# Dilated attention heads of a macaron decoder layer: from dense key tiles to classes of positions modulo 4

## The chip, the cores and the metric

One Trainium2 chip, 8 cores. The batch of 16 sequences is split over the cores, two sequences to each, and the cores share nothing. The metric is the device time of the slowest core in microseconds. Engines are named as in the profile: PE is TensorE (PEld its weight load), DVE is VectorE, ACT is ScalarE, POOL is GpSimd, SP is SyncE.

## The reference

One decoder layer over x (16 sequences of 2048 positions, width 1024). The first and third step are SwiGLU feed-forward networks (FFN) of hidden width 2816, the second is attention, each with a norm ahead and a norm behind:

```
x = x + 1/2 * post1(SwiGLU_1(pre1(x)))
x = x +       post2(W_out [DiffAttn(4 heads) ; DilatedAttn(8 heads)])
x = x + 1/2 * post3(SwiGLU_2(pre3(x)))
```

The part that is changed is the dilated attention. Each of its 8 heads (width 64) mixes three patterns of (window, dilation); query t attends in each to t, t-d, t-2d, ..., t-window:

```
DIL_PATTERNS = ((128, 1), (512, 4), (2048, 16))
for window, dil in DIL_PATTERNS:
    o, lse = dilated_pattern(q, k, v, slopes, window, dil)
w = softmax(stack(lses))          # weights by the softmax denominators
o = sum(w[i] * outs[i])
```

Weighting by denominators means that the three patterns can share one numerator and one denominator: a key that lies in two patterns counts twice. Both kernels use that: they take exp of the scores, multiply by a mask of counts (0 to 3), and divide the sum of the weighted values by the sum of the weights.

## The kernel before, in words

Activations lie transposed (features on partitions, 512 positions to a tile, 4 tiles to a sequence). Two streams of matmuls are woven into one order on PE when the program is built. `ffn_stream` has 8 jobs, each an FFN over two tiles of one sequence: jobs 0 to 3 are the first FFN of sequences 0, 0, 1, 1, jobs 4 to 7 the second. A job has 704 gate and up matmuls (L863) and 352 down matmuls (L742 with operands hT, wsl), all of 512 columns. `attn_stream` does the attention of sequence 0 beside jobs 2 and 3, and that of sequence 1 beside jobs 4 and 5. It has 8 units of two heads. Units 0 to 3 are differential heads (L1100, L1123), 4 to 7 dilated ones. Each unit projects q and k (L959) and V (L980) of a tile, copies them (L968, L972, L992) and runs its jobs. Behind unit 7 comes the out-projection, 4 tiles of 64 matmuls (L742 with operands xnf, qk: these buffers are used again, for the mixed heads and for W_out), with a norm behind it. Its weights are loaded into the place of q and k once unit 7 is done.

The place where one stream hands over to the next is called a seam here. Seam 1: the FFN job 4 needs the out-projection of sequence 0 with its post-norm (DVE L711 and L713, 8 pairs to a tile) and the pre-norm of job 4 (DVE L669, 8 to a tile) for tiles 0 and 1. Seam 2 is the same for sequence 1 and job 6.

The order is set by a planner that simulates costs at build time: of the streams that can go on it takes the one with the lower place. The place of the FFN is its matmul time done, in units of F1 = 457 us; that of attention runs linearly in its own matmul time, so that a sequence's attention, worth A1 us, ends at 0.8 of a unit. Where a stream would have to wait for a semaphore, the other goes on if it has matmuls. The hardware queues then run in that order, with semaphores; nothing is reordered on the chip.

A dilated job before is (Q, m, kt): 512 queries of tile Q, head m, 128 keys of block kt. Scores are one matmul of 68 rows (64 features, 4 rows that carry the position bias) by 512 columns, or 384, 256, 128 on the diagonal (`dil_a`, L1136). Then come an exp on ACT (L1141) and the mask on DVE (L1144, L1149). The values are up to 4 matmuls with the weights P as the stationary operand and V (64 columns and a column of ones) as the moving one, 65 columns each (`dil_b`, L1159). The result has queries on partitions and the denominator as column 64, so the epilogue takes a reciprocal of 4 numbers per partition and one multiplication (L1086, L1087), and `tail` transposes back (L1027).

Of the kernel before, what the change touches and what calls it, by code (L numbers as in the profile page):

```python
# [1317 lines left out]
```

How the kernel before makes its waits and increments, by code:

```python
    def _wait(self, eng, tokens):  # L97
        need = {}
        for t in tokens:
            if t is None:
                continue
            k, v = t
            if v > need.get(k, 0):
                need[k] = v
        for k, v in need.items():
            if self.seen[eng].get(k, 0) >= v:
                continue
            self.seen[eng][k] = v
            sem = self.sems[k]
            self.q[eng].append(lambda e, sem=sem, v=v: e.wait_ge(sem, v))
# [14 lines left out]
    def op(self, eng, fn, reads=(), writes=(), inc=True, t=None):  # L125
        self.te[eng] = self._start(eng, eng, reads, writes) + (OP_US[eng] if t is None else t)
        self._mark(eng, self.te[eng] + HOP, reads, writes)
        self._wait(eng, self._deps(eng, reads, writes))
        if inc:
            self.cnt[eng] += 1
            sem = self.sems[eng]
            self.q[eng].append(lambda e, fn=fn, sem=sem: fn(e).then_inc(sem, 1))
            tok = (eng, self.cnt[eng])
        else:
            self.q[eng].append(lambda e, fn=fn: fn(e))
            tok = (eng, self.cnt[eng] + 1)
        for b in writes:
            b.w = tok
            b.r = {}
        for b in reads:
            if tok[1] > b.r.get(eng, 0):
                b.r[eng] = tok[1]
        return tok
# [1 line left out]
    def dma(self, eng, out, in_, reads=(), writes=(), track=None):  # L145
# [10 lines left out]
        sem = self.sems[key]  # L156
        self.q[eng].append(lambda e, out=out, in_=in_, sem=sem:
                           e.dma_start(out=out, in_=in_).then_inc(sem, 16))
        tok = (key, val)
```

## Time and profile before

| | |
|---|---|
| time, median of 3 runs | 2976.43 us (2972.21 to 2977.8) |
| profiled execution, span of the slowest core (core 1) | 2980.6 us |
| spans of the eight cores in it | 2952.6 to 2980.6 us |
| PE busy | 2807.8 us, 94% of the span |
| DVE, ACT, POOL busy | 1641.0, 1469.9, 768.1 us |

The page gives no other time of the profiled execution than its span, which is 4.2 us (0.14%) above the median of the runs. Matmuls overlap in the pipeline, so the mean length of one in the tables is more than what it adds: a 512-column matmul lasts 383 ns, but 465 of them pass in 100 us. What a matmul adds is called its cadence here, and is read from the starts of neighbouring rows of the timeline.

### The profile page before, as it was taken

To read this page: it belongs to the slowest core of one execution; us is meant where nothing else is said; L and a number is where in the kernel's file an instruction comes from. 1 tells how busy PE (TensorE), PEld (TensorE's weight loads), DVE (VectorE), ACT (ScalarE), POOL (GpSimd) and SP (SyncE) were. 2 spreads that over 40 slices of the span, in tenths; PEclk is the share of its full clock that TensorE was granted. 3 is DMA by queue.
4 is the path that set the end of the run, shared out by engine and by line. 5 is a ranking of instruction groups with operands and counts; after the bars stand their busy time and mean duration, and the time that the engine had idled before them with its cause. 6 is when DMAs were issued, how large, how long until landed. Compare 5 with 4: busy or idle time off the path is not lost.

```text
span 2980.6 us, 59260 instructions; the slowest of 8 cores (2952.6 to 2980.6 us)
## 1 busy us (share of the span) xinstructions
PE 2807.8 (94%) x18494; PEld 1465.8 (49%) x18494; DVE 1641.0 (55%) x3054; ACT 1469.9 (49%) x2644; POOL 768.1 (26%) x1028
## 2 busy tenths in 40 slices
PE   6999989999999889999989999999999999999997
PEld 2444434445666545554434466665555443444443
DVE  4340751556755566665767666557766585542523
ACT  2313422346566767774543366677777453113112
POOL 1313423341111121003752101111000474123123
PEclk9999999999999999999999999999999999999998
DMA  7888886585533454125986514224312598545636
GB/s 143 174 157 197 227 187 199 143 233 133 132 107 85 97 124 103 47 66 136 262 255 177 157 45 125 71 62 108 80 49 65 139 274 225 172 160 147 171 98 177
DMA packets 185166, 425.14 MB, mean 143 GB/s; under 512 B 24512, under 2 KB 42176, under 8 KB 184256
## 3 DMA queue, kind: packets, MB, share of 16 engines
q0 software_dynamic: 64704, 218.67, 31.5%
q1 hardware_dynamic: 78016, 136.08, 16.1%
q10 hardware_dynamic: 42144, 66.60, 6.4%
q8 instruction: 160, 2.62, 0.4%
q14 instruction: 142, 1.16, 0.1%
HBM read 399.50 MB, written 99.09 MB: 167 GB/s over the span
## 4 chain that ended last, share of the span: by engine, by line
PE 76%; DVE 7%; DMA 6%; issue 5%; ACT 4%; POOL 1%; ACTq 0%; SPq 0%; DVEq 0%; POOLq 0%
PE ps L863 35%; PE ps L742 17%; PE ps L959 6%; PE ps L1123 4%; PE ps L1100 4%; PE ps L1136 4%; PE ps L980 3%; PE ps L1159 2%; DVE xr L713 2%; DMA qk<-c_aug 2%; DVE xnf L711 1%; DMA wsl<-wd_s 1%; DMA xnf<-xT 1%; DMA xr<-x_s 1%; POOL rst L560 1%
## 5 line engine op out<-in xcount | busy, mean ns | idle before, releaser
L863 PE MATMUL ps<-xnh,wsl 128*128 128x512 bf16 x5632 | 1321.6, 383 | 43.3 <-DVE sg L872 12.1
L863 PEld LDWEIGHTS ps<-xnh,wsl 128*128 128x128 bf16 x5632 | 541.2, 98 | 654.6 <-issue 86.5
L742 PE MATMUL ps<-hT,wsl 128*128 128x512 bf16 x2816 | 659.9, 383 | 20.6 <-DMA wsl<-wd_s 10.8
L872 DVE SCALAR_TENSOR_TENSOR sg<-sg,ps 128x512 f32<-128x512 f32 x352 | 239.5, 686 | 519.5 <-ACT sg L870 491.8
L870 ACT ACTIVATE sg<-ps 128x512 f32<-128x512 f32 x352 | 208.4, 597 | 532.3 <-PE ps L863 477.5
L560 POOL TENSOR_TENSOR rst<-rst,sq 128x512 f32<-128x512 f32 x276 | 341.1, 1244 | 396.6 <-ACT sq L558 391.9
L742 PEld LDWEIGHTS ps<-hT,wsl 128*128 128x128 bf16 x2816 | 271.5, 98 | 326.9 <-issue 38.4
L1108 ACT ACTIVATE Pt<-ps 128x512 bf16<-128x512 f32 x576 | 307.1, 578 | 204.7 <-PE ps L1100 154.4
L158 POOL DMA_DIRECT2D wsl<-wgu_s x286 | 155.7, 545 | 945.4 <-PE ps L863 514.7
L1141 ACT ACTIVATE Pt<-ps 128x512 bf16<-128x512 f32 (+3 forms) x640 | 311.9, 536 | 103.5 <-PE ps L1136 46.4
L959 PE MATMUL ps<-xnf,winw 128*128 128x512 bf16 x1024 | 294.7, 379 | 10.3 <-ACT qk L972 2.9
L877 DVE SCALAR_TENSOR_TENSOR hT<-sg,ps 128x512 bf16<-128x512 f32 x352 | 238.5, 684 | 117.2 <-PE ps L863 115.8
L158 POOL DMA_DIRECT2D wsl<-wd_s x232 | 126.5, 546 | 511.7 <-PE ps L742 161.5
L1123 PE MATMUL ps<-Vt,Pt 128*128 128x129 bf16 x2176 | 223.3, 219 | 5.1 <-DVE o L1068 2.1
L1136 PE MATMUL ps<-qk 68*128 68x512 bf16 (+3 forms) x640 | 217.0, 349 | 7.5 <-ACT Pt L1141 7.0
L1100 PE MATMUL ps<-qk 68*128 68x256 bf16 (+1 forms) x1152 | 213.4, 266 | 7.5 <-ACT Pt L1108 6.1
L1149 DVE TENSOR_TENSOR Pt<-Pt,masks 128x512 bf16<-128x512 bf16 x384 | 158.7, 427 | 93.4 <-ACT Pt L1141 86.0
L1123 PEld LDWEIGHTS ps<-Vt,Pt 128*128 128x128 bf16 x2176 | 163.5, 97 | 92.3 <-issue 29.3
L1159 PEld LDWEIGHTS ps<-Vt,Pt 128*128 128x128 bf16 x2176 | 138.2, 98 | 110.2 <-issue 13.7
L1159 PE MATMUL ps<-Vt,Pt 128*128 128x65 bf16 x2176 | 170.5, 194 | 1.7 <-DVE Vt L955 0.4
L980 PE MATMUL ps<-winw,xnf 128*128 128x128 bf16 x2048 | 154.0, 219 | 4.2 <-DVE qk L968 1.8
L968 DVE CAST qk<-ps 64x512 bf16<-64x512 f32 x128 | 87.9, 687 | 125.2 <-DMA qk<-c_aug 71.1
(83 smaller groups left out, 2474.8 us busy)
## 6 DMA issues: line engine op xcount, KB each, us to landing
wsl<-wd_s POOLq DMA_DIRECT2D x232, 352.0 KB, 4.4
wsl<-wgu_s POOLq DMA_DIRECT2D x286, 256.0 KB, 4.2
xr<-x_s SPq DMA_DIRECT2D x256, 256.0 KB, 6.5
xr<-xT SPq DMA_DIRECT2D x112, 256.0 KB, 8.0
x_s<-xr ACTq DMA_DIRECT2D x112, 256.0 KB, 5.7
wsl<-wgu POOLq DMA_DIRECT2D x66, 256.0 KB, 6.8
outT<-xr ACTq DMA_DIRECT2D x64, 256.0 KB, 4.5
winw<-win POOLq DMA_DIRECT2D x48, 256.0 KB, 4.5
```

What stands on the lines that cost most here:

```text
L158: e.dma_start(out=out, in_=in_).then_inc(sem, 16))
L560: S.op(POOL, lambda e: e.tensor_tensor(rst[ri][:], rst[ri][:], sq[si][:], ALU.add), reads=[B_rst[ri], B_sq[si]], writes=[B_rst[ri]])
L742: S.op(PE, lambda e, k=k, w_fn=w_fn, pb=pb: e.matmul(ps[pb][:], w_fn(k), rhs(k), start=(k == 0), stop=(k == nk - 1)), reads=w_bufs + [rhs_ ...
L863: S.op(PE, lambda e, wi=wi, pb=pb, kc=kc, tl=tl: e.matmul(ps[pb][:], wsl[wi][:, kc * 128:(kc + 1) * 128], xnh[:, kc, tl * TT:(tl + 1) * TT ...
L959: S.op(PE, lambda e, kc=kc, w=w, pb=pb: e.matmul(ps[pb][:], winw[:, w, kc * 128:(kc + 1) * 128], xnf[:, tt, kc, :], start=(kc == 0), stop= ...
L980: S.op(PE, lambda e, kc=kc, tq=tq: e.matmul(ps[pb][:, tq * 128:(tq + 1) * 128], xnf[:, tt, kc, tq * 128:(tq + 1) * 128], winw[:, 2, kc * 1 ...
L1100: S.op(PE, lambda e, m=m: e.matmul(ps[pb][:, m * 256 + c0:m * 256 + 256], qk[0:68, 2 + m, kt * 128:(kt + 1) * 128], qk[0:68, m, q0 + c0:q0 ...
L1108: S.op(ACT, lambda e: e.activation(pv, sv, AF.Exp, bias=bimm, scale=SCALE), reads=[B_ps[pb]], writes=[B_Pt[pi]])
L1123: S.op(PE, lambda e, m=m, uq=uq: e.matmul(ps[ACC[m]][:, uq * 129:uq * 129 + 129], Pt[pi][:, m * 256 + uq * 128:m * 256 + uq * 128 + 128], ...
L1136: S.op(PE, lambda e: e.matmul(ps[pb][:, c0:TT], qk[0:68, 2 + m, kt * 128:(kt + 1) * 128], qk[0:68, m, Q * TT + c0:(Q + 1) * TT], start=Tru ...
L1141: S.op(ACT, lambda e: e.activation(Pt[pi][:, c0:TT], ps[pb][:, c0:TT], AF.Exp, bias=bimm, scale=SCALE), reads=[B_ps[pb]], writes=[B_Pt[pi] ...
L1159: S.op(PE, lambda e, uq=uq: e.matmul(ps[ACC[m]][:, uq * 65:uq * 65 + 65], Pt[pi][:, uq * 128:(uq + 1) * 128], Vt[:, kt, 65 * m:65 * m + 65 ...
```

## The change

The dilated heads no longer visit all 128-key blocks densely. The queries of a tile are stored by their class modulo 4 (4 classes of 128), and the jobs are:

- Far and own blocks (Q, m, b), b = 0 to Q: for each class r, the 128 queries of class r against the 128 keys of class r of tile b (patterns of dilation 4 and 16). That is 4 matmuls of 128 columns, whose stationary keys are read with a step of 4 positions.
- Local jobs (Q, m, -2) and (Q, m, -1): the window of 128 with dilation 1, as matmuls of 256 and 128 columns against the 4 key blocks of the tile and the last one of the tile before.

The score columns of a unit fall from 34,816 (80 jobs) to 18,176 (36 jobs). In the value product V, beside 64 columns of ones, is now the stationary operand and P the moving one, so that the output comes transposed (features on partitions), with the denominator repeated in 64 rows. The tail's transposes go for the dilated units. The epilogue now is, per block of two heads: two ACT copies of 64x512 that bring the denominators together, four DVE reciprocals of 128x128, two DVE multiplications, and the store. The two accumulators are held until it is over (`held.add("acc")`), and the first value job of the next block waits for that.

V is needed in two orders: by position (V1, a ring of 3 tiles) and by class (V2). `spread_v` makes the second from the first through DRAM, with 2 DMAs out and 2 back per tile on SP's queue, each of 512 rows of 128 bytes. V2 lies in the place of Otok and o0, which the differential units use, so `take_over` waits for their last tail. The position rows (c_aug) grow from 4 to 8. A1 goes from 462.5 to 404.3.

```
-                S.op(PE, lambda e: e.matmul(
-                    ps[pb][:, c0:TT], qk[0:68, 2 + m, kt * 128:(kt + 1) * 128], qk[0:68, m, Q * TT + c0:(Q + 1) * TT],
+                for i, (c, kt, r0, j0, w) in enumerate(todo):
+                    if b >= 0:
+                        rows = 72 if b == Q else 68
+                        n, lhs = 128, qk[0:rows, 2 + m, b * TT + i:(b + 1) * TT:4]
+                        rhs, out = qk[0:rows, m, Q * TT + r0:Q * TT + r0 + 128], ps[pb][:, c:c + 128]
+                    else:
+                        n, lhs = 4 * w, qk[0:68, 2 + m, kt * 128:kt * 128 + 128]
...
-                        ps[ACC[m]][:, uq * 65:uq * 65 + 65], Pt[pi][:, uq * 128:(uq + 1) * 128],
-                        Vt[:, kt, 65 * m:65 * m + 65], start=(kt == 0 and uq == 0), stop=(kt == 4 * Q + uq),
+                        n, lhs, vb = 128, V2[:, kt, 64 * m:64 * m + 128], B_V2[b]
+                        rhs, out = Pt[pi][:, c:c + 128], ps[ACC[m]][:, r0:r0 + 128]
...
+                if last and m == 1:
+                    held.add("acc")
+                    drv.spawn(dil_epilogue(u, Q))
...
+            def spread_v(u, tt):
+                n = 4 * u + tt
+                v1, p = 4 * (n % 3), n % 2
+                yield ("t", lambda: B_V1[n % 3].tw)
+                for m in range(2):
+                    S.dma(SP, v_d[p, m].rearrange("(c q) d -> q c d", c=4), V1[:, v1:v1 + 4, 128 * m:128 * m + 64],
...
+                for m in range(2):
+                    S.dma(SP, V2[:, 4 * tt:4 * tt + 4, 128 * m:128 * m + 64],
+                          v_d[p, m].rearrange("(j r) d -> j r d", r=4),
...
+                for m in range(2):
+                    S.op(ACT, lambda e, m=m: e.activation(lb[64 * m:64 * m + 64, :], A[m][64 - 64 * m:128 - 64 * m, :], AF.Identity),
+                for c in range(4):
+                    yield from idle(DVE, 1.0)
+                    S.op(DVE, lambda e, c=c: e.reciprocal(lb[:, 128 * c:128 * c + 128], lb[:, 128 * c:128 * c + 128]),
+                         reads=[B_lb], writes=[B_lb], t=1.2)
+                for m in range(2):
+                    rows = slice(64 * m, 64 * m + 64)
+                    S.op(DVE, lambda e, m=m, rows=rows: e.tensor_tensor(
+                        mst[rows, p, :].rearrange("p (j r) -> p r j", r=4),
...
+                        if not isd and jb in (heads[jb[0]][0][0], heads[jb[0]][1][0]):
+                            yield ("w", lambda: "acc" not in held)
+                        if not isd and jb[2] >= 0:
+                            yield ("w", lambda: (u, jb[2]) in spread)
...
-        A1 = 462.5
+        A1 = 404.3
```

The first place is PE's queue inside a dilated unit. Before (unit 7 of sequence 0, a piece of tile 3), scores of 512 columns (L1136) and four value matmuls of 65 columns (L1159) alternate, with two FFN matmuls (L863) here and there:

```order
L1159 MATMUL ps<-Vt,Pt 128x65
L1136 MATMUL ps<-qk 128x512
L863 MATMUL ps<-xnh,wsl 128x512 x2
L1159 MATMUL ps<-Vt,Pt 128x65 x4
L1136 MATMUL ps<-qk 128x512
L1159 MATMUL ps<-Vt,Pt 128x65 x4
L1136 MATMUL ps<-qk 128x512
L1159 MATMUL ps<-Vt,Pt 128x65 x4
```

Now (unit 7 of sequence 0, where tile 1 passes to tile 2; scores are L1212, values L1257 with oo for V2 and Vt for V1, the q and k projection L976, the down matmuls L753 with hT, wsl):

```order
L1257 MATMUL ps<-Pt,oo 128x128 x4
L1212 MATMUL ps<-qk 128x256 x2
L976 MATMUL ps<-xnf,winw 128x512 x2
L753 MATMUL ps<-hT,wsl 128x512 x44
L1257 MATMUL ps<-Pt,oo 128x128 x4
L1212 MATMUL ps<-qk 128x256
L1212 MATMUL ps<-qk 128x128 x2
L976 MATMUL ps<-xnf,winw 128x512 x2
L1257 MATMUL ps<-Pt,oo 128x128 x4
L1212 MATMUL ps<-qk 128x128 x4
L976 MATMUL ps<-xnf,winw 128x512 x2
L1257 MATMUL ps<-Pt,oo 128x128 x4
```

Scores and values are now of like size, and the FFN matmuls stand in one piece of 44 where the accumulators are held.

The second place is PE's queue at seam 1, from the last dilated value matmuls of sequence 0 through the start of the out-projection (L742 before and L753 now, with xnf, qk; L541 and L552 are the column sums of the norms). Before:

```order
L863 MATMUL ps<-xnh,wsl 128x512 x4
L1159 MATMUL ps<-Vt,Pt 128x65
L863 MATMUL ps<-xnh,wsl 128x512 x8
L1027 MATMUL ps<-ident,Otok 128x128 x4
L863 MATMUL ps<-xnh,wsl 128x512 x76
L742 MATMUL ps<-xnf,qk 128x512 x72
L863 MATMUL ps<-xnh,wsl 128x512 x8
L541 MATMUL ps<-sq,ones_bf 128x512
L863 MATMUL ps<-xnh,wsl 128x512 x24
L742 MATMUL ps<-hT,wsl 128x512 x6
L742 MATMUL ps<-xnf,qk 128x512 x8
L742 MATMUL ps<-hT,wsl 128x512 x2
```

Now, at the same place:

```order
L1257 MATMUL ps<-Pt,oo 128x128 x4
L1257 MATMUL ps<-Pt,Vt 128x4x64 x3
L1257 MATMUL ps<-Pt,Vt 128x4x32 x2
L1257 MATMUL ps<-Pt,oo 128x128 x4
L552 MATMUL ps<-sq,ones_bf 128x512
L753 MATMUL ps<-xnf,qk 128x512 x72
L552 MATMUL ps<-sq,ones_bf 128x512
L753 MATMUL ps<-xnf,qk 128x512 x10
L552 MATMUL ps<-sq,ones_bf 128x512
L753 MATMUL ps<-xnf,qk 128x512 x54
L552 MATMUL ps<-sq,ones_bf 128x512 x2
L753 MATMUL ps<-xnf,qk 128x512 x64
```

The FFN matmuls of job 3 (76, 8, 24 of gate and up, and all 352 of down) that stood between the last values and job 4 are gone from here; they now stand earlier in the queue. The rows that follow these are the column sums, 8 matmuls of job 4, the last 56 of the out-projection and then job 4. From the start of the out-projection to the piece of 128 with which job 4 goes on there are 272 matmuls in all.

The third place is PE's queue at seam 2 (sequence 1, jobs 5 and 6), where the order before reads as at seam 1: 76 gate and up matmuls ahead of the out-projection, then 8 and 38 and the 352 down matmuls between its pieces. Now:

```order
L1257 MATMUL ps<-Pt,oo 128x128 x4
L753 MATMUL ps<-hT,wsl 128x512 x72
L753 MATMUL ps<-xnf,qk 128x512 x72
L753 MATMUL ps<-hT,wsl 128x512 x8
L552 MATMUL ps<-sq,ones_bf 128x512
L753 MATMUL ps<-hT,wsl 128x512 x36
L753 MATMUL ps<-xnf,qk 128x512 x12
L552 MATMUL ps<-sq,ones_bf 128x512
L753 MATMUL ps<-xnf,qk 128x512 x52
L552 MATMUL ps<-sq,ones_bf 128x512 x2
L753 MATMUL ps<-xnf,qk 128x512 x64
L552 MATMUL ps<-sq,ones_bf 128x512 x2
```

Here 72 down matmuls of job 5 are left ahead of the out-projection and 44 behind its first piece; from the start of the out-projection there are 316 matmuls up to job 6.

## Rows read from the trace of the kernel before

**Rows 1.** The page, part 1: busy time of each engine.

```profile
PE 2807.8 (94%) x18494; PEld 1465.8 (49%) x18494; DVE 1641.0 (55%) x3054; ACT 1469.9 (49%) x2644; POOL 768.1 (26%) x1028
```

**Rows 2.** Windows: busy time (x matmuls or instructions), clock granted to PE, DMA share, GB/s.

```profile
400.00:500.00 100.00, 100.00 (x465) 45.31 (x463) 40.14 (x62) 20.63 (x35) 27.55 (x43) 1.00 0.72 196
1026.10:1355.20 329.10, 305.62 (x2735) 171.90 (x2734) 219.57 (x518) 241.29 (x486) 42.98 (x63) 0.98 0.36 84
1373.40:1527.30 153.90, 141.78 (x649) 62.46 (x648) 97.17 (x84) 80.93 (x145) 101.63 (x99) 1.00 0.80 232
2014.00:2323.20 309.20, 303.66 (x2780) 172.78 (x2778) 218.30 (x526) 232.93 (x471) 27.36 (x51) 1.00 0.28 75
2341.00:2503.20 162.20, 149.48 (x666) 65.25 (x665) 104.47 (x88) 83.73 (x150) 105.76 (x103) 0.97 0.78 234
2460.00:2480.00 20.00, 16.22 (x55) 6.07 (x54) 15.77 (x19) 6.37 (x11) 8.92 (x11) 0.74 0.87 248
```

**Rows 3.** The page, part 5: the costliest groups; scores and values of the dilated heads.

```profile
L1136 PE MATMUL ps<-qk 68*128 68x512 bf16 (+3 forms) x640 | 217.0, 349 | 7.5 <-ACT Pt L1141 7.0
...
L1159 PE MATMUL ps<-Vt,Pt 128*128 128x65 bf16 x2176 | 170.5, 194 | 1.7 <-DVE Vt L955 0.4
```

**Rows 4.** Timeline of PE inside a dilated unit of sequence 1: start, length, instruction.

```profile
2202.52 0.38 PE L1136 MATMUL ps<-qk 68*128 68x512 bf16 x1
2202.74 0.61 PE L980 MATMUL ps<-winw,xnf 128*128 128x128 bf16 x8
2203.18 0.29 PE L1159 MATMUL ps<-Vt,Pt 128*128 128x65 bf16 x4
2203.31 0.59 PE L863 MATMUL ps<-xnh,wsl 128*128 128x512 bf16 x2
```

**Rows 5.** Chain that ended last, 1020 to 1075 us: a wait in sequence 0.

```profile
1027.45 8.50 DMA qk<-c_aug
```

**Rows 6.** Timeline of PE at seam 1: out-projection and job 4 start.

```profile
1373.40 2.97 PE L742 MATMUL ps<-xnf,qk 128*128 128x512 bf16 x13
...
1527.34 1.03 PE L863 MATMUL ps<-xnh,wsl 128*128 128x512 bf16 x4
```

**Rows 7.** Timeline of DVE at the seams: post-norms (L711, L713), pre-norms (L669), idle in brackets.

```profile
1399.41 0.69 DVE L711 TENSOR_TENSOR xnf<-xnf,rst 128x512 f32<-128x512 f32 x1
...
1400.95 0.68 DVE L711 TENSOR_TENSOR xnf<-xnf,rst 128x512 f32<-128x512 f32 x1
...
1427.09 0.69 DVE L711 TENSOR_TENSOR xnf<-xnf,rst 128x512 f32<-128x512 f32 x1 [6.61 <-ACT rst L549]
...
1446.04 3.21 DVE L669 SCALAR_TENSOR_TENSOR xnh<-xr,gains,rst 128x512 bf16<-128x512 f32 x2
...
1467.41 0.68 DVE L711 TENSOR_TENSOR xnf<-xnf,rst 128x512 f32<-128x512 f32 x1
...
1487.01 3.21 DVE L669 SCALAR_TENSOR_TENSOR xnh<-xr,gains,rst 128x512 bf16<-128x512 f32 x2
...
1504.24 3.07 DVE L669 SCALAR_TENSOR_TENSOR xnh<-xr,gains,rst 128x512 bf16<-128x512 f32 x3 [4.75 <-DMA xr<-x_s]
...
2464.56 1.44 DVE L669 SCALAR_TENSOR_TENSOR xnh<-xr,gains,rst 128x512 bf16<-128x512 f32 x2 [0.54 <-DMA xr<-x_s]
```

**Rows 8.** The page, part 6: DMA issues, KB each, us to landing.

```profile
qk<-wout POOLq DMA_DIRECT2D x16, 256.0 KB, 7.7
```

**Rows 9.** Lines, forms kept apart (mean ns): an ACT copy, reciprocals of two widths.

```profile
L972 ACT ACTIVATE qk<-ps 64x512 bf16<-64x512 f32 x128 | 75.5, 590 | 22.0 <-DMA qk<-c_aug 15.8 <-PE ps L1136 1.8 <-PE ps L1159 1.3
...
L1064 DVE RECIPROCAL sml<-ps 128x2 f32<-128x2 f32 x128 | 21.7, 170 | 52.3 <-PE ps L1123 44.9 <-PE ps L959 0.5
...
L1086 DVE RECIPROCAL sml<-ps 128x4 f32<-128x4 f32 x64 | 11.3, 176 | 3.7 <-PE ps L1159 3.6
```

**Rows 10.** DMA view: a queue's packets and share of 16 engines; a 128 KB store.

```profile
q1 hardware_dynamic: 78016, 136.08, 16.1%
...
mix_s<-mst ACTq DMA_DIRECT2D x64, 128.0 KB, 2.2
```

More of the change, by code:

```diff
@@ L447, in build_program @@
         B_V = line("V", NTT)
+        B_V1 = line("V1_", 3)
+        B_V2 = line("V2_", NTT)
+        B_vd = line("vd", 2)
+        B_lb = Buf("lb")
         B_Otok = line("Otok", 8)
@@ L923, in attn_seq @@
             ready = set()
+            tails = set()
+            spread = set()
             for tt in range(NTT):
@@ L1129, in diff_b, with pieces @@
                 return 2 * len(uqs) * SMALL
+            def pieces(job):
+                Q, m, b = job
+                if b >= 0:
+                    return [(r * 128, 4 * b + r, r * 128, 0, 128) for r in range(4)]
+                if b == -2:
+                    return [(0, 4 * Q, None, 0, 64), (256, 4 * Q + 1, None, 32, 64)]
+                out = [(0, 4 * Q + 2, None, 64, 64), (256, 4 * Q + 3, None, 96, 32)]
+                return out + ([(384, 4 * Q - 1, None, 0, 32)] if Q else [])
             def dil_a(u, job, pend):
-                Q, m, kt = job
@@ L1141, in dil_a @@
[L1141 to L1149 removed]
+                todo = pieces(job)
@@ new lines, in dil_a @@
+                slope = ALL_S[UNIT_SLOPES[u][m]]
+                parts = [(0, 512, slope * 512.0 * (b - Q))] if b >= 0 else [(0, min(total, 384 if b == -1 else 512), 0.0)]
+                if b == -1 and Q:
+                    parts.append((384, 512, slope * -512.0))
+                for c0, c1, bias in parts:
+                    S.op(ACT, lambda e, c0=c0, c1=c1, bias=bias: e.activation(
+                        Pt[pi][:, c0:c1], ps[pb][:, c0:c1], AF.Exp, bias=float(bias), scale=SCALE),
+                        reads=[B_ps[pb]], writes=[B_Pt[pi]], t=0.18 + 0.42 * (c1 - c0) / TT)
@@ new lines, in attn_seq @@
+            dil_order, heads = [], []
+            for Q in range(NTT):
+                far = [[(Q, m, b) for b in range(Q)] for m in range(2)]
+                near = [[(Q, m, -2), (Q, m, -1)] for m in range(2)]
+                own = [[(Q, m, Q)] for m in range(2)]
+                if Q == 0:
+                    dil_order += near[0] + near[1] + own[0] + own[1]
+                else:
+                    dil_order += far[0][:1] + far[1][:1] + far[0][1:] + near[0] + own[0] + far[1][1:] + near[1] + own[1]
+                heads.append([[job for job in dil_order if job[0] == Q and job[1] == m] for m in range(2)])
@@ L1220, in attn_seq @@
                 yield from advance(99)
+                if u == 3:
+                    S.fence(B_V, B_V1)
+                    S.op(DVE, lambda e: e.memset(V1[:, :, 64:128], 1.0), writes=B_V1)
+                    begin(4, 0)
+                    yield from advance(99)
+            yield ("w", lambda: "acc" not in held)
             S.fence(B_xnf[0] , B_mixr[0:1])
```

201 lines of the change are left out of this document (127 added, 74 removed).

## The prediction

> **What bounds the kernel now.** I read the page first: PE is busy for 94% of the span [rows 1], so time can come from fewer PE columns, or be lost where PE stands still. Then the windows. From 400 to 500 us 465 matmuls of 512 columns pass in 100 us, 0.2151 us each, with PE never idle: that is the cadence against which I count loss [rows 2]. A dilated stage loses little: in sequence 0 PE is busy for 305.6 of 329.1 us, in sequence 1 for 303.7 of 309.2 [rows 2]. The seams, from the out-projection to the next job, lose little too, and the reason matters. At seam 1, 649 matmuls in 153.9 us are 139.6 us of cadence, so 14.3 us are lost; at seam 2, 666 matmuls in 162.2 us leave 18.9 [rows 2]. The reader is to see that the out-projection itself is only 256 of these: the rest is FFN of jobs 3 and 5, and that is the cover under which the norms run.
>
> How long are the norms? The DVE timeline tells. The out-projection starts at 1373.4 [rows 6], the first post-norm pair 26.0 us later, the second tile's at 1427.1 after 6.6 us of idling, then pre-norm 0 from 1446.0, post-norm of tile 2 from 1467.4, pre-norm 1 from 1487.0, whose last three instructions end at 1507.3 [rows 7]. So this chain, which job 4 needs, takes 134 us. Job 4 starts at 1527.3, since FFN was still left [rows 6]. At seam 2 pre-norm 1 ends at 2466.0 [rows 7], 125 us after the out-projection's start at 2341.0 [rows 2].
>
> **The change part by part.**
>
> *PE work.* Removed are 640 score matmuls [rows 3], 278,528 columns at 0.2151/512 = 0.42 ns: 117 us. The timeline agrees, 0.22 us from one score matmul to the next row [rows 4]. Four value matmuls of 65 columns take from 2203.18 to 2203.31 [rows 4], 32 ns each: 2176 of them [rows 3] are 70 us. 128 transposes of 128 columns go; eight matmuls of that size take 0.44 us [rows 4], 55 ns each: 7 us. Added are 944 score and 944 value matmuls, 290,816 columns in all. Most are 128 wide, 55 ns or 0.43 ns a column: 125 us. Sum: 125 - 194 = **-69 us**, say -68. The score matmuls that read keys with a step of 4 load 640 such weights; no row has a strided load. Bounds: nothing, if it hides as the others do, and 55 ns each, as if it stood beside the matmul, 35 us. I take nothing, as the plain loads of 128 columns hide, and keep 35 for the range.
>
> *Seam 1.* The order shows the real price. Before, all of job 3's down matmuls and over 100 of gate and up stood behind the last values; now none do. The planner filled the holds of the accumulators with them (the piece of 44 is one of 32 such holds), so that FFN has run out before attention ends. What is left for PE from the out-projection to job 4 is 272 x 0.2151 = 58.5 us of work, beside a chain of C us. Ahead of it lies another uncovered stretch: W_out goes into the place of q and k, so its load follows the last epilogue. That load lands 7.7 us after its issue [rows 8], and epilogue and issues come on top. Bounds 8 and 20 us; I take 17, since eight loads go through one queue.
>
> For C the measured 134 and 125 are upper bounds. Below: a pair that nothing disturbs takes 1.54 us (1399.41 to 1400.95), eight 12.3, and a pre-norm instruction 1.0 us (3.07 for three) [rows 7]. With 26.0 to the first pair and 6.6 idle, 26.0 + 12.3 + 6.6 + 12.3 + 8.2 + 12.3 + 8.2 = 86 us. What stretches the pairs stays in part: POOL is busy for 101.6 us of this window [rows 2], mainly with the sums of squares of these norms, and it keeps them. What goes are the weight loads that share POOL's queue and the DMA engines, 0.80 busy there [rows 2]. I take C = 115, two thirds of the way from 86 to the mean of 134 and 125. Loss at seam 1: 17 + 115 - 58.5 = 73.5, less the 14.3 lost before: **+59 us**.
>
> *Seam 2.* 72 down matmuls, 15.5 us, cover the W_out load. Then 316 x 0.2151 = 68 us of work stand beside the same chain: 115 - 68 = 47, less 18.9: **+28 us**.
>
> *Clock.* Where PE was starved the granted clock falls: 0.74 in 2460 to 2480 [rows 2], of two levels 1.2 and 2.4 GHz a mixture, which costs 0.26 x 20 = 5 us. The bare seams will show more of it. Bounds 0 and 10; I take **+5**.
>
> *Holds.* In each of 32 blocks the accumulators wait for two ACT copies, 0.59 us each, four reciprocals and two multiplications of about 0.69. Reciprocals of 2 and 4 columns take 170 and 176 ns [rows 9], 3 ns a column; 128 columns are 0.55 us, four 2.2. In all 4.8 us and handovers, under the 44 FFN matmuls, 9.5 us. So nothing. Without that cover each us of excess would cost 32.
>
> *ACT and DVE.* Exp and mask calls fall from 80 to 36 a unit. What PE idles in the dilated stages is 23.5 and 5.5 us [rows 2]; of the first, waits for c_aug like the one of 8.5 us [rows 5] stay, and there are three. Bounds 0 and -29, I take **-6**.
>
> *V spread.* A tile goes out and back through DRAM, 1024 packets a leg, 64 for each of 16 engines. Queue q1 shows 78,016 packets in 16.1% of 16 x 2980.6 us, 98 ns each [rows 10]. A leg is then 6.3 us and a landing like the 2.2 us of a 128 KB store [rows 10]; two legs 17 us at most, and 4.4 at least. In the order 75 to 105 matmuls, 16 to 23 us, stand between a tile's V projection and the first value job that needs it. I take nothing: the wait is at the edge of its cover.
>
> The Trainium skill ("DMA: Bandwidth & Descriptors", Specifications) speaks against this change: below 512 bytes a transfer doesn't reach line rate, as it is done as read-modify-write, and these are of 128 bytes. If that doubled a packet's price, two legs would take about 30 us, the case of the third rival. No row here has such packets in number.
>
> *Sum.* 2980.6 - 68 + 59 + 28 + 5 - 6 = 2998.6 us. The profiled execution lies 4.2 us above the median, so as a time **2995 us**, 0.6% slower.
>
> **The rivals.** Measured times tell about 0.2% (6 us) from no change.
>
> First, *the gain is kept* (faster). The seams' extra is 2C - 142.5, so C decides: at 106 us the change is even, below 102 it is faster by over 0.2%. For it: with no weight loads in the way, DVE could run its pairs near the undisturbed 1.54 us, and loads of x come back sooner (4.75 us of idling for one at 1504 [rows 7]). Against it: POOL's own adds stay. With C = 92 the time is 2995 - 46 = 2949.
>
> Second, *even*: C between 102 and 108, or the seams a little longer and the relief on ACT whole, 2970 to 2982.
>
> Third, *V comes late*: two legs of 30 us outlast a cover of 16 to 23 by 7 to 14. If one tile in each of the 8 units, that with least cover, stalls by 10 us, it is +80, 3075; from 98 ns a packet upward it begins to count. Against it: DMA share in the dilated stages is only 0.36 and 0.28 [rows 2].
>
> Fourth, *strided weights* cost their upper bound: 2995 + 35 = 3030. The gain of PE would then be half; it is the change not doing what it says.
>
> **How the numbers follow.** Slower by the seams, 2983 to 3033: 0.45. Gain kept, 2935 to 2970: 0.27. Even: 0.12. V late: 0.09. Strided loads: 0.07. The time is that of the first. The range leaves out about 1 in 10 on each side: below, the longer half of the gain (2945), above, most of V late: 3055. The likeliest case has its own range, 2983 to 3033, from C = 109 to 134. Faster 0.27, same 0.12, slower 0.61.
>
> **What would show it.** Dilated matmuls busy over fewer us at the same cadence; a pure stretch of PE idling of 60 to 90 us between the last values of sequence 0 and job 4, and 35 to 65 us before job 6, with a low granted clock in it; DVE, POOL and ACT working there in turn; the four reciprocals at 0.5 to 1.2 us with FFN matmuls beside them; loads of V2 landing before their value jobs. The prediction is wrong if PE's idle at the two seams together is below 100 us (then faster), if waits on V2 or on the accumulators recur inside the units (then slower), or if 128-column score matmuls with strided keys stand 110 ns apart.

## The result, and the profile after

The changed kernel is slower: ratio 1.0352 to the kernel before, 95% interval [1.0316, 1.0388]. Its profiled execution took 3085.76 us, with a span of 3084.1 us on the slowest core (core 2), 103.5 us more than that of the kernel before. The direction was forecast, the size was not: 2995 us were predicted, with 3055 as the upper end. Undisturbed executions alone are compared here and below.

Page, part 1, of the changed kernel, the row that answers to [rows 1]:

```profile
PE 2776.4 (90%) x17438; PEld 1463.0 (47%) x17438; DVE 1701.8 (55%) x2706; ACT 1349.0 (44%) x2367; POOL 779.6 (25%) x1028
```

PE is busy for 31 us less, but the span is 103 us longer: PE stands still for 308 us, 173 before. Windows of the changed kernel, as in [rows 2]: the dilated stage of sequence 0, seam 1, the dilated stage of sequence 1, seam 2.

```profile
1037.20:1436.10 398.90, 366.47 (x2631) 208.56 (x2629) 246.00 (x335) 204.52 (x389) 73.59 (x110) 0.96 0.46 109
1436.10:1577.60 141.50, 74.25 (x276) 28.82 (x274) 111.61 (x100) 68.25 (x122) 95.36 (x71) 0.75 0.82 224
2057.50:2444.00 386.50, 366.81 (x2656) 208.04 (x2655) 256.32 (x357) 193.13 (x370) 54.77 (x90) 0.99 0.40 105
2444.00:2603.30 159.30, 97.22 (x389) 39.22 (x388) 100.12 (x102) 64.17 (x116) 85.63 (x74) 0.79 0.83 219
```

The seams hold matmuls of 512 columns, so the cadence of 0.2151 us can be applied to their counts. Seam 1: 276 matmuls are 59.4 us, 82.1 of 141.5 are lost, 14.3 before. Seam 2: 389 are 83.7, so 75.6 are lost, 18.9 before. Together the seams lose 124.5 us more, most of the result. The clock granted in them is 0.75 and 0.79. In the dilated stages PE is idle for 32.4 and 19.7 us, where it was 23.5 and 5.5 [rows 2]: 23 us more, and the clock of the first is 0.96 for 0.98, some 8 us of its 399.

Timeline of PE in the changed kernel, at seam 1 (first four rows) and seam 2; the first rows of seam 2 also give the cadence of four matmuls of 128 columns, 0.23 us (L1257 to the row behind it):

```profile
1435.73 0.58 PE L1257 MATMUL ps<-Pt,oo 128*128 128x128 bf16 x4
1461.31 0.58 PE L552 MATMUL ps<-sq,ones_bf 128*128 128x512 bf16 x1 [25.00 <-POOL sq L575]
1461.69 17.80 PE L753 MATMUL ps<-xnf,qk 128*128 128x512 bf16 x72
...
1577.63 16.36 PE L874 MATMUL ps<-xnh,wsl 128*128 128x512 bf16 x64
...
2439.88 0.39 PE L1257 MATMUL ps<-Pt,oo 128*128 128x128 bf16 x4
2440.11 1.03 PE L753 MATMUL ps<-hT,wsl 128*128 128x512 bf16 x4
...
2443.81 15.70 PE L753 MATMUL ps<-hT,wsl 128*128 128x512 bf16 x72
2459.35 15.70 PE L753 MATMUL ps<-xnf,qk 128*128 128x512 bf16 x72
...
2603.30 10.21 PE L874 MATMUL ps<-xnh,wsl 128*128 128x512 bf16 x40
```

At seam 1 the last values start at 1435.7, the out-projection at 1461.7, job 4 goes on at 1577.6. The chain C from out-projection to job is 116 us at seam 1 and 144 at seam 2. Why the second is longer stands in DVE's timeline of the changed kernel, at seam 1 (first three rows) and seam 2:

```profile
1435.50 0.69 DVE L722 TENSOR_TENSOR hT<-hT,rst 128x512 f32<-128x512 f32 x1
...
1458.56 0.68 DVE L722 TENSOR_TENSOR ysb<-ysb,rst 128x512 f32<-128x512 f32 x1
...
1485.25 1.64 DVE L722 TENSOR_TENSOR xnf<-xnf,rst 128x512 f32<-128x512 f32 x1
...
2510.51 1.64 DVE L722 TENSOR_TENSOR hT<-hT,rst 128x512 f32<-128x512 f32 x1
...
2519.44 0.69 DVE L722 TENSOR_TENSOR xnf<-xnf,rst 128x512 f32<-128x512 f32 x1
...
2543.92 1.64 DVE L722 TENSOR_TENSOR ysb<-ysb,rst 128x512 f32<-128x512 f32 x1
...
2560.48 0.75 DVE L680 SCALAR_TENSOR_TENSOR xnh<-xr,gains,rst 128x512 bf16<-128x512 f32 x1 [1.09 <-DMA xr<-x_s]
```

The pairs with hT and ysb are the post-norms of the two tiles of the FFN job before, job 3 and job 5. At seam 1 they come first: DVE has them and the last epilogue from 1435.5 to 1485.2, while PE waits and does the first tile of the out-projection, and the pairs of the out-projection (xnf) follow. At seam 2 they stand among and behind those of the out-projection, ahead of the first pre-norm (xnh), and lengthen the chain.

Lines of the changed kernel, forms kept apart (mean ns), the new epilogue and the weight loads of the scores:

```profile
L1136 DVE RECIPROCAL lb<-lb 128x128 f32<-128x128 f32 x128 | 121.3, 948 | 6.7 <-ACT lb L1131 1.9 <-DVE lb L1136 0.5
L1140 DVE TENSOR_TENSOR mst<-ps,lb 64x512 bf16<-64x512 f32 x64 | 83.1, 1298 | 8.9 <-DVE lb L1136 5.4 <-PE ps L753 0.2
...
L1212 PEld LDWEIGHTS ps<-qk 68*128 68x128 bf16 x688 | 57.0, 108 | 12.9 <-issue 0.4
```

A reciprocal of 128 columns takes 0.95 us, not the 0.55 extrapolated from [rows 9], and a multiplication that writes bf16 with a step of 4 elements 1.30, not 0.69. The epilogue is 2 x 0.59 + 4 x 0.95 + 2 x 1.30 = 7.6 us and handovers, and it shares DVE with other work.

DMA view of the changed kernel, queue q1 as in [rows 10], and the two legs of the spread (KB, us to landing):

```profile
q1 hardware_dynamic: 145600, 144.21, 17.5%
...
v_s<-Vt SPq DMA_DIRECT2D x64, 64.0 KB, 2.2
oo<-v_s SPq DMA_DIRECT2D x64, 64.0 KB, 2.5
```

Each leg lands in 2.2 to 2.5 us. Some of PE's waits in the dilated stages of the changed kernel (total us, times, longest), of sequence 0 (first two rows) and sequence 1:

```profile
PE ps L1257 <- DMA oo<-v_s: 3.5, 1, 3.5
...
PE ps L1257 <- DVE mst L1140: 2.8, 9, 0.4
...
PE ps L874 <- DVE sg L883: 6.9, 5, 3.5
PE ps L1257 <- DVE mst L1140: 3.4, 8, 0.8
```

The waits of L1257 for L1140, the multiplication that ends a hold, are 6.2 us in both stages together. All of PE's waits for DVE there sum to 29.7 us, 4.5 in the kernel before; 21.6 of them are for DVE's share of the FFN (sg L883 and hT L888), half of these by the FFN matmuls that fill holds (L874). So the cover of a hold can wait itself. From the last values to the end of the second multiplication a hold lasts 8 to 46 us in the trace, half of them over 13, as the four reciprocals take turns with DVE's other work.

### The profile page after: what moved, and what is told of

It reads as the page before. It is cut to its first block, busy times and chain, and to the rows that moved or that the text cites. A ratio compares the mean times of both kernels' runs of the same rounds, so it can differ in the third digit from the quotient of the medians.

```text
span 3084.1 us, 55108 instructions; the slowest of 8 cores (3067.0 to 3084.1 us)
## 1 busy us (share of the span) xinstructions
PE 2776.4 (90%) x17438; PEld 1463.0 (47%) x17438; DVE 1701.8 (55%) x2706; ACT 1349.0 (44%) x2367; POOL 779.6 (25%) x1028
## 3 DMA queue, kind: packets, MB, share of 16 engines
q0 software_dynamic: 64704, 218.67, 29.7%
q1 hardware_dynamic: 145600, 144.21, 17.5%
## 4 chain that ended last, share of the span: by engine, by line
PE 69%; DVE 13%; issue 6%; DMA 5%; ACT 4%; POOL 1%; ACTq 0%; DVEq 0%; SPq 0%; POOLq 0%
PE ps L874 30%; PE ps L753 19%; PE ps L976 5%; PE ps L1178 4%; PE ps L1155 4%; PE ps L1000 3%; DVE xr L724 2%; PE ps L1257 2%; DMA qk<-c_aug 2%; PE ps L1212 2%; DVE xnf L722 2%; DVE mst L1140 1%; DVE lb L1136 1%; DVE sg L883 1%; DMA xr<-x_s 1%
## 5 line engine op out<-in xcount | busy, mean ns | idle before, releaser
L874 PE MATMUL ps<-xnh,wsl 128*128 128x512 bf16 x5632 | 1305.6, 385 | 68.0 <-DVE xnh L680 17.3
L874 PEld LDWEIGHTS ps<-xnh,wsl 128*128 128x128 bf16 x5632 | 545.7, 99 | 721.3 <-issue 139.1
L753 PE MATMUL ps<-hT,wsl 128*128 128x512 bf16 x2816 | 658.4, 381 | 12.2 <-DMA wsl<-wd 8.7
L883 DVE SCALAR_TENSOR_TENSOR sg<-sg,ps 128x512 f32<-128x512 f32 x352 | 239.0, 685 | 473.2 <-ACT sg L881 425.4
L571 POOL TENSOR_TENSOR rst<-rst,sq 128x512 f32<-128x512 f32 x276 | 348.8, 1271 | 522.4 <-ACT sq L569 517.1
L1163 ACT ACTIVATE Pt<-ps 128x512 bf16<-128x512 f32 x576 | 309.1, 578 | 253.0 <-PE ps L1155 201.0
L753 PEld LDWEIGHTS ps<-hT,wsl 128*128 128x128 bf16 x2816 | 270.2, 98 | 307.1 <-issue 22.5
L976 PE MATMUL ps<-xnf,winw 128*128 128x512 bf16 x1024 | 285.4, 379 | 12.5 <-DVE qk L985 4.2
L888 DVE SCALAR_TENSOR_TENSOR hT<-sg,ps 128x512 bf16<-128x512 f32 x352 | 237.0, 681 | 93.4 <-PE ps L874 89.8
L1220 ACT ACTIVATE Pt<-ps 128x512 bf16<-128x512 f32 x336 | 170.0, 533 | 89.7 <-PE ps L1212 44.3
L1233 DVE SCALAR_TENSOR_TENSOR Pt<-Pt,masks 128x512 bf16<-128x512 bf16 x192 | 131.6, 704 | 138.1 <-ACT Pt L1220 136.2
L1178 PEld LDWEIGHTS ps<-Vt,Pt 128*128 128x128 bf16 x2176 | 164.4, 97 | 88.9 <-issue 22.3
L753 PE MATMUL ps<-xnf,qk 128*128 128x512 bf16 x512 | 132.4, 420 | 25.6 <-ACT rst L566 13.8
L1000 PEld LDWEIGHTS ps<-winw,xnf 128*128 128x128 bf16 x2048 | 130.7, 99 | 37.3 <-issue 27.8
L976 PEld LDWEIGHTS ps<-xnf,winw 128*128 128x128 bf16 x1024 | 93.3, 97 | 72.4 <-issue 22.9
```

Of the source, the lines that this page charges most:

```text
L571: S.op(POOL, lambda e: e.tensor_tensor(rst[ri][:], rst[ri][:], sq[si][:], ALU.add), reads=[B_rst[ri], B_sq[si]], writes=[B_rst[ri]])
L753: S.op(PE, lambda e, k=k, w_fn=w_fn, pb=pb: e.matmul(ps[pb][:], w_fn(k), rhs(k), start=(k == 0), stop=(k == nk - 1)), reads=w_bufs + [rhs_ ...
L874: S.op(PE, lambda e, wi=wi, pb=pb, kc=kc, tl=tl: e.matmul(ps[pb][:], wsl[wi][:, kc * 128:(kc + 1) * 128], xnh[:, kc, tl * TT:(tl + 1) * TT ...
L883: S.op(DVE, lambda e, tl=tl, pb=pb: e.scalar_tensor_tensor(sg[tl][:], sg[tl][:], 1.0, ps[pb][:], ALU.add, ALU.mult), reads=[B_sg[tl], B_ps ...
L888: S.op(DVE, lambda e, pb=pb, f=f, tl=tl: e.scalar_tensor_tensor(hT[:, tl, f, :], sg[tl][:], 0.5, ps[pb][:], ALU.mult, ALU.mult), reads=[B_ ...
L976: S.op(PE, lambda e, kc=kc, w=w, pb=pb: e.matmul(ps[pb][:], winw[:, w, kc * 128:(kc + 1) * 128], xnf[:, tt, kc, :], start=(kc == 0), stop= ...
```

## The experiments

The theory: the hold of the accumulators makes the planner put FFN matmuls into the 32 holds, and these are missing as cover at the seams. The rivals: the epilogue's own price on DVE, the spread of V, strided weights, the placing constant.

**The hold alone, in the kernel before.** No instruction is added; the planner holds the next block's values back.

```
+            def free_acc():
+                yield ("d", 0.0)
+                yield ("d", HOLD)          # 10.0
+                held.discard("acc")
...
+                    if m == 1:
+                        held.add("acc")
+                        drv.spawn(free_acc())
...
+                        if not isd and jb[2] == 0:
+                            yield ("w", lambda: "acc" not in held)
```

> The kernel before with a hold alone: after each block of two dilated heads the planner keeps the next block's value matmuls back for 10 us of its time; no instruction and no wait is added. 36 and 8 FFN matmuls are then left at seam 1 (84 and 230 in the kernel before), 57 and 195 at seam 2 (82 and 222). Theory (holds eat cover): seam 1 loses about 65 us more, seam 2 about 10, 2978 + 75 = 3053, range 3025 to 3080. Rivals 1 and 2: nothing of their causes is in it, 2978 within 15.

Measured: 1.0284 [1.023, 1.0339] to the kernel before, with times of 3056.6 to 3073.7 us. Timeline of PE of this run at seam 1:

```profile
1438.62 6.64 PE L742 MATMUL ps<-hT,wsl 128*128 128x512 bf16 x30
1448.33 17.39 PE L742 MATMUL ps<-xnf,qk 128*128 128x512 bf16 x72
...
1577.64 16.65 PE L863 MATMUL ps<-xnh,wsl 128*128 128x512 bf16 x64
```

Windows of this run: seam 1 from the last values on, seam 2.

```profile
1437.10:1577.60 140.50, 78.23 (x316) 31.98 (x315) 110.80 (x96) 72.18 (x128) 102.60 (x79) 0.79 0.79 216
2418.10:2567.10 149.00, 118.42 (x523) 51.80 (x522) 74.79 (x76) 76.22 (x135) 95.29 (x90) 0.90 0.77 216
```

The same bare seam, with a chain of 129 us, in a kernel that has nothing else of the change. By their counts the seams lose 72.5 and 36.5 us, 76 more than in the kernel before, and the span is 80 longer: a hold that adds no work and no wait costs this by the order it brings. The loss at the seams thus needs neither the new epilogue nor the spread.

**Early release.** ACT copies the numerators off the accumulators too, and the next block may start after four copies.

```
+                    S.op(ACT, lambda e, m=m: e.activation(pos[64 * m:64 * m + 64], cls(A[m][64 * m:64 * m + 64, :]), AF.Identity),
+                         reads=[B_ps[ACC[m]]], writes=[B_mst[p]])
+                held.discard("acc")
...
+                S.op(DVE, lambda e: e.tensor_tensor(pos, pos, cls(lb[:, :]), ALU.mult),
+                     reads=[B_mst[p], B_lb], writes=[B_mst[p]])
```

> Early release: the numerators are copied off the accumulators by ACT too, so that the next block's value matmuls wait for four copies and not for the reciprocals and multiplications. In PE's order 109 and 195 FFN matmuls then stand ahead of and inside the out-projection of sequence 0 (0 and 8 in the changed kernel), 117 and 217 for sequence 1 (80 and 52). Theory (the holds eat the FFN matmuls that covered the seams): the loss at the seams falls from 83 and 76 us back to about 15 to 20 each, 3085 - 125 = 2960, range 2930 to 2985, so faster than the kernel before by 0 to 1.5%. Rival 1 (the epilogue's own work on DVE and ACT is the price): none of that work goes and two copies come, so 3085 within 20. Rival 2 (V through DRAM is late): as rival 1.

Measured: 3045.79 us in a single execution, so no interval; 40 us less than the profiled execution of the changed kernel and far from 2960. Lines of this run, ACT's two kinds of copies with the idle time ahead of them, and PE's waits in its dilated stage of sequence 0:

```profile
L1137 ACT ACTIVATE mst<-ps 64x512 bf16<-64x512 f32 x64 | 83.2, 1300 | 1.6
...
L1135 ACT ACTIVATE lb<-ps 64x512 f32<-64x512 f32 x64 | 37.8, 591 | 105.9 <-DVE mst L1145 98.8 <-issue 5.1 <-PE ps L1259 1.1
```

```profile
PE ps L1259 <- ACT mst L1137: 18.2, 21, 2.6
PE ps L1259 <- DMA oo<-v_s: 10.3, 2, 8.6
```

The seams had their cover again: they lose 24 and 6 us by the counts of their windows. But ACT's next copies waited 98.8 us in all for the last block's multiplication, which takes 1.31 us and not the 0.69 of the plan, and the copies write with a step, 1.30 us each. PE's waits on these copies, and on V, now lie bare; that this comes of there being less FFN in a block was not tested.

**The epilogue's price, with the holds kept.** Two runs in the order of the changed kernel: reciprocals of 2 columns, and an epilogue whose reads of PSUM are stepped and whose writes are not.

```
-                    S.op(DVE, lambda e, c=c: e.reciprocal(lb[:, 128 * c:128 * c + 128], lb[:, 128 * c:128 * c + 128]),
+                    S.op(DVE, lambda e, c=c: e.reciprocal(lb[:, 128 * c:128 * c + 2], lb[:, 128 * c:128 * c + 2]),
```

> Each of the 128 reciprocals takes 2 columns and not 128, in the same order; the other columns of the denominators are left undivided. Reciprocals cost 121 us on DVE in the changed kernel and would cost about 22. Theory (holds eat cover): the order and with it the bare seams stay; gained are only the bits of an epilogue that stand bare, 5 to 20 us: 3065 to 3080. Rival 1 (epilogue price on DVE): 60 us or more, below 3025.

```
-                        mst[rows, p, :].rearrange("p (j r) -> p r j", r=4),
-                        A[m][rows, :].rearrange("p (r j) -> p r j", r=4),
...
+                        mst[rows, p, :].rearrange("p (j r) -> p j r", r=4),
+                        A[m][rows, :].rearrange("p (r j) -> p j r", r=4),
...
```

> The changed kernel with its holds, in the same order; only the epilogue's steps are moved: ACT copies denominators with a stepped read of PSUM, and DVE's two multiplications write without a step (1.30 us each with it, 0.69 expected). Theory (holds and the epilogue's price): the seams stay bare, and 64 x 0.6 = 38 us less on DVE gain less than the 100 us less of cheap_recip did (32 us): 5 to 15 us, 3075. If a hold's length on the chip alone were the price: more than 25 us, below 3060.

Measured: 1.0248 [1.0219, 1.0277] and 1.0275 [1.0213, 1.0338], 3052 to 3055 us and 3055 to 3081. Windows of the two dilated stages, first with the short reciprocals:

```profile
1037.80:1427.70 389.90, 361.61 (x2631) 206.35 (x2629) 199.41 (x336) 205.75 (x389) 73.42 (x110) 0.98 0.46 111
2040.90:2414.00 373.10, 361.74 (x2656) 206.90 (x2655) 210.62 (x357) 194.47 (x370) 54.66 (x90) 0.99 0.42 109
```

and with the plain writes:

```profile
1037.80:1424.80 387.00, 357.30 (x2591) 205.77 (x2629) 228.69 (x336) 205.87 (x389) 74.00 (x110) 0.98 0.46 112
2045.90:2418.60 372.70, 359.05 (x2614) 207.31 (x2655) 238.59 (x357) 194.28 (x370) 54.78 (x90) 0.99 0.41 108
```

Either shortens the stages by 9 to 12 and 13 to 14 us. Both expectations of the theory were low (5 to 20 and 5 to 15 us; about 32 and, from the spans, 25 measured). The second run's interval overlaps that of the changed kernel (1.0316 to 1.0388), the first's does not. So the epilogue's price is a second cause, which I had not given its size. How it acts is shown in part alone. PE's waits for the multiplication that ends a hold, 6.2 us, are gone in both runs. Those for DVE's share of the FFN hardly change with the short reciprocals (20.4 us for 21.6), more with the plain writes (15.2). The rest of the gain isn't placed. Taking 100 us of DVE off gained little more than taking 39 off, so the gain doesn't go with DVE's work.

**The spread of V**, with one partition moved per DMA in place of 128 (V by classes is then ones):

```
-                    S.dma(SP, v_d[p, m].rearrange("(c q) d -> q c d", c=4), V1[:, v1:v1 + 4, 128 * m:128 * m + 64],
+                    S.dma(SP, v_d[p, m].rearrange("(c q) d -> q c d", c=4)[0:1], V1[0:1, v1:v1 + 4, 128 * m:128 * m + 64],
```

> The spread of V by classes moves one partition per DMA (4 rows of 128 bytes and not 512), with all waits kept; V by classes is otherwise ones. Theory (holds eat cover): 3085 within 10, since waits for these loads take 3.5 us of PE's time on the slowest core. Rival 2 (rows of 128 bytes are late or hold up other transfers): 40 us or more faster, below 3045.

Measured: 1.0324 [1.0293, 1.0355], 3074 to 3079 us: 7 to 11 us below the profiled execution, with intervals that overlap. The spread costs about 10 us at most and is not the cause.

**Strided weights**, with neighbouring keys in their place:

```
-                        n, lhs = 128, qk[0:rows, 2 + m, b * TT + i:(b + 1) * TT:4]
+                        n, lhs = 128, qk[0:rows, 2 + m, b * TT + 128 * i:b * TT + 128 * i + 128]
```

> The 640 class score matmuls take their stationary keys from 128 neighbouring positions and not with a step of 4, in the same order; the scores are those of other keys. Rival 3 (a strided weight load costs more): up to 35 us faster, 3050. Theory (holds and the epilogue's price make the loss): 3085 within 8, since the weight loads of these matmuls last 108 to 115 ns beside 97 to 100 for plain ones and hide under the matmuls.

Measured: 1.0304 [1.0242, 1.0367]; the span falls from 3084.1 to 3073.7 us. Weight loads of this run (lines, forms apart):

```profile
L1212 PEld LDWEIGHTS ps<-qk 68*128 68x128 bf16 x688 | 54.6, 99 | 14.2 <-issue 1.4
```

A strided load costs some 10 ns more and hides; the interval does not tell the run from the changed kernel.

**The placing constant** back to 462.5:

```
-        A1 = 404.3
+        A1 = 462.5
```

> The changed kernel with A1 as it was (462.5), which lets attention go first for longer. In PE's order 42 and 8 FFN matmuls then cover seam 1 (0 and 8), 88 and 96 seam 2 (80 and 52). Theory (holds eat the cover, whatever the place): gained are these 42 + 52 matmuls, about 20 us, 3065, range 3055 to 3085. Rival 4 (the constant is what bares the seams): the seams are covered as before, 100 us or more, below 2985.

Measured: 1.0237 [1.0185, 1.0289], 3054 to 3063 us, some 28 us less, where 94 matmuls of cover had come back (20 us). The constant is a small part; with it as before, seam 1 is still bare: from the last values to job 4 it loses 75 us, 82 in the changed kernel.

**Early release in class order.** Copies and multiplication write without a step; the mixed heads stay in class order, and the out-projection reads them permuted. The same with the other constant.

```
-                                     lambda k, tt=tt: mixr[:, tt % 2, k, :],
+                                     lambda k, tt=tt: mixr[:, tt % 2, k, :] if k < 4 else mixr[:, tt % 2, k, :].rearrange("p (r j) -> p j r", r=4),
```

> Early release, and three more things: the mixed heads stay in class order in SBUF and DRAM, so that ACT's copies and DVE's multiplication write without a step (1.30 us each with it), the out-projection reads them permuted, and the planner is told 0.95 us for a reciprocal and waits for the multiplication before the next copies. Theory: early release gained only 40 us since its ACT copies stood in ACT's queue behind the last block's multiplication (99 us of idle before them, 35 us of PE's waits on them), and these go: 3044 - 35 to 50, 3000, range 2965 to 3020. Rival 5 (a dilated stage needs its FFN cover for other latencies: copies, masks, V): what ACT gives back is lost elsewhere, 3044 within 15.

> As early_class, with A1 462.5. Cover in order 121 and 195 FFN matmuls at seam 1, 119 and 195 at seam 2 (125 and 151, 130 and 272 with 404.3). Theory: about the same time as early_class, within 15 us, as the sum of cover is about equal.

Measured: 1.0503 [1.0422, 1.0585] and 1.0532 [1.0469, 1.0594], both slower than the changed kernel. The second is close to the first, as expected; the first missed by far. Lines of early_class, the out-projection:

```profile
L753 PE MATMUL ps<-xnf,qk 128*128 128x512 bf16 x512 | 311.9, 786 | 0.0
```

It was 115.7 us, 379 ns a matmul, in the kernel before. Of every eight, the last four read permuted rows. Timeline of PE in this run, one such group at seam 2 and the row behind it:

```profile
2534.99 4.48 PE L753 MATMUL ps<-xnf,qk 128*128 128x512 bf16 x8
2539.30 0.40 PE L552 MATMUL ps<-sq,ones_bf 128*128 128x512 bf16 x1
```

Eight take 4.31 us; without four at the cadence of 0.2151, 3.45 us are left for the permuted ones, 0.86 us each, four times a plain one. In the whole trace a permuted one lasts 1.04 us on average. I had moved a price of 1.30 us on ACT and DVE to PE, where nothing covers it.

The Trainium skill ("SBUF — State Buffer", section "Door 1: The DMA port swizzle") says that SBUF is read at full rate only with two or more hits in a line of 16 bytes. The permuted rows step 256 bytes from one element to the next and the strided keys 8, and the runs agree with both (0.86 us a matmul for 0.22; 108 ns a weight load for 99). Writes with a step of 8 bytes were slow all the same, the 1.30 us above. It says as well that access that isn't contiguous in PSUM slows matmuls; ACT's reads of PSUM with such a step, below, were not slowed, and a matmul with one was not timed apart.

**Early release in position order.** ACT reads PSUM with a step and writes plain rows; the out-projection is as it was.

```
+                    S.op(ACT, lambda e, m=m: e.activation(cls(lb[64 * m:64 * m + 64, :]), pos(A[m][64 - 64 * m:128 - 64 * m, :]), AF.Identity),
+                    S.op(ACT, lambda e, m=m: e.activation(cls(mst[64 * m:64 * m + 64, p, :]), pos(A[m][64 * m:64 * m + 64, :]), AF.Identity),
...
+                S.op(DVE, lambda e: e.tensor_tensor(mst[:, p, :], mst[:, p, :], lb[:, :], ALU.mult),
```

> Early release with the heads brought back to position order by ACT's copies, which read the accumulators in PSUM with a step and write SBUF without one; reciprocals and multiplication go without a step, and the out-projection reads plain rows. PE's order is that of early_class, which lost its gain in the out-projection: 512 of its matmuls took 312 us of PE and not 132, as half of them read permuted rows. Theory: those 180 to 200 us go and nothing else: 3136 - 180 to 200, 2945, range 2920 to 2970, so faster than the kernel before. Rival 5 (a dilated stage needs its cover for other latencies): 2985 or more.

> As early_pos with A1 380: cover in order 118 and 228 FFN matmuls at seam 1, 125 and 237 at seam 2 (125 and 151, 130 and 272 in early_pos). Theory: cover is enough at both, so within 12 us of early_pos.

Measured: 0.9948 [0.9924, 0.9972] (2959 to 2979 us), and with A1 380 0.9883 [0.9833, 0.9933] (2945 to 2953): by 0.5% and 1.2% faster than the kernel before. The first lies at the upper end of the theory's range and clear of rival 5; A1 was worth some 20 us, where 12 were expected at most. Windows of the second: dilated stage 0, seam 1, dilated stage 1.

```profile
1036.50:1348.00 311.50, 285.82 (x2286) 170.86 (x2285) 207.09 (x313) 198.08 (x378) 39.37 (x63) 0.98 0.46 102
1348.00:1500.00 152.00, 133.48 (x604) 59.03 (x603) 74.72 (x72) 79.80 (x142) 100.66 (x102) 0.96 0.80 219
2029.00:2302.90 273.90, 263.99 (x2217) 163.67 (x2216) 194.12 (x301) 186.63 (x359) 23.11 (x43) 1.00 0.34 81
```

Page, part 1, of the same run:

```profile
PE 2739.6 (93%) x17438; PEld 1452.3 (49%) x17438; DVE 1614.9 (55%) x2674; ACT 1389.5 (47%) x2433; POOL 763.1 (26%) x1028
```

Seam 1 loses 152.0 - 604 x 0.2151 = 22 us, and PE idles in the dilated stages for 25.7 and 9.9: nearly what [rows 2] shows of the kernel before. So a dilated stage by classes needs no more cover than the old one, once its epilogue is short and nothing is held. ACT's stepped copy lasts as long as a plain one (lines of this run):

```profile
L1137 ACT ACTIVATE mst<-ps 64x512 bf16<-64x512 f32 x64 | 37.9, 592 | 1.6
```

**One seam bared by the constant alone** (330), all instructions the same:

> As early_pos_380, the fastest so far, with A1 330: the same instructions in another order, in which seam 1 keeps its cover (113 and 217 FFN matmuls, 118 and 228 with 380), and seam 2 has lost it (0 and 8, 125 and 237 with 380). Theory (a bare seam costs its norm chain less the out-projection's own work): seam 2 loses 45 to 75 us more, 2945 + 60 = 3005, range 2985 to 3025. If where the FFN matmuls stand did not matter: 2945 within 15.

Measured: 1.0156 [1.0134, 1.0178], 3022 to 3028 us: 77 us above the run with 380, at the upper end of what was expected. Timeline of PE at seam 2, last values and out-projection:

```profile
2393.28 0.38 PE L1260 MATMUL ps<-Pt,oo 128*128 128x128 bf16 x4 [0.22 <-DVE Pt L1236]
2431.39 17.32 PE L753 MATMUL ps<-xnf,qk 128*128 128x512 bf16 x72 [37.73 <-DMA xnf<-mix_s]
...
2539.49 16.35 PE L874 MATMUL ps<-xnh,wsl 128*128 128x512 bf16 x64
```

With no cover the start of the seam alone cost 37.7 us here, for the load of the mixed heads, and then a chain of 108. Where FFN matmuls stand is worth 77 us with the work unchanged.

## Why the prediction was right about the seams and wrong in its size

- **Seams.** Right as a cause: two runs bare a seam by order alone and lose about 80 us each, and cover brought back, with a short epilogue, brings the time back. The chain C = 115 was met at seam 1 (116), in part by luck: the four bare seams shown here took 108 to 144, and the prediction has none of the post-norms of job 3 that stand on DVE there. Many of the pairs take 3.1 us and not 1.5, before and after; what stretches them was not tested.
- **Seam 1's start** was sized at 17 us of bounds 8 to 20, and measured 25.6 (1436.1 to 1461.7). PE's queue has the column sum of job 3's post-norm ahead of the out-projection, and it waited 25.0 us for POOL's sums. I had looked at the load of W_out alone, and had that too short as well: its eight parts were issued from 1444.9 on and landed from 1454.0 to 1473.8, 9.1 to 25.2 us after their issue for the 7.7 of [rows 8]. The first tile needs all eight, so without the column sum it would have ended only some 2 us sooner. Seam 1 came to +68 and not +59.
- **Seam 2** used the same C. Measured were 144 us, because job 5's post-norms of two tiles stand on DVE in the same chain (38 us of DVE's time there). Before, these lay at another time; the order showed where the matmuls had gone and I didn't ask which norms would come with them. +57 and not +28. The 5 us for the clock are in these windows, so the seams gave 124.5 where 92 were forecast.
- **Holds at nothing** is the step that failed outright. It rested on 3 ns a column from two forms of 2 and 4 columns, where the wide one takes 7.4 (0.95 us for 128), on 0.69 us for a multiplication that took 1.30 with its step, and on 44 matmuls as the cover of every hold. The epilogue was 7.6 us plus DVE's other work, over 13 in half of the holds, not 4.8. It still came nearly under its cover: waits at the end of a hold are 6.2 us. What the prediction left out is that the cover can wait itself: PE's waits for DVE's share of the FFN are 21.6 us in the two stages. The dilated stages idle 23 us more and run at a lower clock, where I forecast 6 us less (the relief of ACT and DVE). The two runs with a cheaper epilogue win 25 to 32 us of the whole back. With early release (A1 380) the waits for DVE's share of the FFN fall to 9.0 us, which speaks for the holds rather than the epilogue's price as their cause; no run tells the two fully apart.
- **V spread and strided weights** were rightly put at nothing: within 11 us each.
- **PE work**, -68 us: the durations behind it hold (four matmuls of 128 columns in 0.23 us, 57 ns each, for 55). With the holds gone PE is busy for 2739.6 us, 68 less than before; 37 us of that reach the span, and the time falls 1.2% below the kernel before.
- **The balance.** Forecast were +18 us on the span, measured +103.5. Of the 85 between, the seams are 32, and the dilated stages 41 with the clock's 12 (8 in the first, about 1% of 387 in the second). About 12 us are not placed by a row.

The third rival's rule speaks of rows of 128 bytes. The Trainium skill ("DMA: Bandwidth & Descriptors", Specifications) would have them slow; here 67,584 packets more on q1 raised its share from 16.1% of 16 x 2980.6 us to 17.5% of 16 x 3084.1, 957 us or 14 ns each. That is 8.5 bytes a nanosecond, about half of the 17.7 of the average packet before, so the trace agrees that small rows are slow by the byte. But the prediction had given each of them the 98 ns of that average packet, which carries 1.7 KB, and the rival twice that; both were far too much.

## What to carry to other kernels

When a change shortens one engine's work in an interleaved order, ask what the freed stage was covering and what was covering the next one: a hold that a planner fills with other work is not free, because this work is then missing where a chain of norms has to be covered, and because it can itself wait for another engine. Before costing a hold, read the durations of its instructions in the form in which they will run (width, step of the write), and release a shared accumulator by a copy where the copy is much shorter than what follows. When an operand must be permuted, put the step into ACT's read of PSUM, not into a write to SBUF and least into what PE reads.
